# Attention's gate: the sigmoid's affine step on GpSimd instead of DVE, and the gate's product behind a unit's first table product

## The edit

`half`, the affine step that makes the sigmoid, becomes an instruction of GpSimd's list, one unit ahead of `grr`. DVE's `gate(u)` keeps the product alone and stands behind the first `mult` of unit u itself, no more behind the last `mult` of the unit before.

```diff
@@ -664,9 +664,7 @@
             def gate(u):
                 hp = u // 4
-                e.wait_ge(S["tnh"], u + 1)
-                e.tensor_scalar(out=TG[u % 3][:, :], in0=TG[u % 3][:, :], scalar1=0.5, scalar2=0.5, op0=ALU.mult, op1=ALU.add).then_inc(S["vg1"], 1)
-                e.wait_ge(S["vg1"], u + 1)
+                e.wait_ge(S["gts"], u + 1)
                 e.scalar_tensor_tensor(out=TG[u % 3][:, :], in0=PR[gbank[u]][:, :], scalar=cc(C_GA + hp), in1=TG[u % 3][:, :],
                                        op0=ALU.add, op1=ALU.mult).then_inc(S["vgt"], 1)
@@ -705,9 +703,9 @@
-            gate(0)
             for u in range(16):
                 mult(u, 0)
+                gate(u)
                 if u >= 2:
                     final(u - 2)
                 if u >= 1:
@@ -716,8 +714,6 @@
                 if u >= 1:
                     recip(u - 1, 1)
                 mult(u, 2)
-                if u < 15:
-                    gate(u + 1)
             final(14)
             recip(15, 0)
@@ -911,7 +907,15 @@
+            def half(u):
+
+                e.wait_ge(S["tnh"], u + 1)
+                e.tensor_scalar(out=TG[u % 3][:, :], in0=TG[u % 3][:, :], scalar1=0.5, scalar2=0.5, op0=ALU.mult, op1=ALU.add).then_inc(S["gts"], 1)
+
+            half(0)
             for u in range(16):
+                if u < 15:
+                    half(u + 1)
                 if u == 11:
                     e.wait_ge(S["ak"], 20)
                     loadw(1, win, 2048, "wqh")
```

More of the change, by code:

```diff
@@ L168, in build_nc @@
              "ini ipool der lbe lbs lb1 lb2 "
-             "av ak aq ag sc pv kev qev tnh exa exb exc tabx vva vg1 vgt mula mulb mulc rec fin gpr "
+             "av ak aq ag sc pv kev qev tnh exa exb exc tabx vva gts vgt mula mulb mulc rec fin gpr "
              "pz pq pvh pg pT pA pKV pO pSS pY0 pY1 "
```

## The program it belongs to

```python
h = jnp.einsum('btd,de->bte', x, w_in) + b_in
q_a, k_a, v_a, g_a, q_h, z_fwd, z_bwd, i_h, g_h = jnp.split(h, split_at, axis=-1)
o_a = neighbourhood_attention(heads_a(q_a), heads_a(k_a), heads_a(v_a), rpb)
o_a = o_a * jax.nn.silu(g_a)
...   # o_h: the recurrence over (q_h, z_fwd, z_bwd, i_h), gated by silu(g_h)
y = jnp.einsum('bte,ed->btd', jnp.concatenate([o_a, o_h], axis=-1), w_out) + b_out
r = (DEEPNORM_ALPHA * x + y).astype(jnp.float32)   # then LayerNorm
```

## Where the time went without the edit

| what | value |
|---|---|
| median of 3 runs | 754.71 us (754.44 to 755.28) |
| profiled execution, its own time | 755.58 us |
| its span, slowest core | 754.0 us (cores 747.3 to 754.0) |
| busy: PE, DVE, ACT, POOL | 537.6, 481.2, 387.4, 278.3 us |
| chain that ended last: DVE, PE, issue, ACT, POOL | 28%, 25%, 18%, 12%, 6% |
| L912 POOL, rb<-tg,rb, 16 times | mean 1850 ns |
| L698 DVE RECIPROCAL, 32 times | mean 1748 ns |
| L668 DVE, tg<-tg, 16 times | shortest 426, median 1486, longest 1493 ns |
| L670 DVE, tg<-pr,cst,tg, 16 times | median 751 ns |

### Its profile

One profiled execution on the slowest core, in us unless ns is written; L12 is line 12 of the kernel. 1 busy time (PEld: TensorE's weight loads), 2 busy tenths in 40 slices (PEclk: granted clock), 3 DMA queues, 4 the chain that ended last, 5 costly groups with the idle time before them and its releaser, 6 DMA issues.

```text
span 754.0 us, 12030 instructions; the slowest of 8 cores (747.3 to 754.0 us)
## 1 busy us (share of the span) xinstructions
PE 537.6 (71%) x3439; PEld 251.8 (33%) x3488; DVE 481.2 (64%) x855; ACT 387.4 (51%) x643; POOL 278.3 (37%) x246
## 2 busy tenths in 40 slices
PE   0698488888877667777767775667777767786682
PEld 0244244444433323333333332233333322333230
DVE  1131069999998755665666665568977667667363
ACT  1002276767664345555555555578955666654322
POOL 6000001222222221344444444245544456664548
PEclk9999889999998689999999988789998888789696
DMA  9999931212174800000000006301102211113123
GB/s 179 170 174 244 243 74 47 99 50 99 50 141 70 113 0 1 2 1 1 1 2 2 0 2 106 62 1 57 58 8 77 85 57 57 57 56 112 56 98 126
DMA packets 32416, 53.44 MB, mean 71 GB/s; under 512 B 1632, under 2 KB 26336, under 8 KB 32224
## 3 DMA queue, kind: packets, MB, share of 16 engines
q0 software_dynamic: 19808, 17.83, 16.9%
q1 hardware_dynamic: 12544, 34.84, 14.0%
HBM read 56.86 MB, written 8.39 MB: 87 GB/s over the span
## 4 chain that ended last, share of the span: by engine, by line
DVE 28%; PE 25%; issue 18%; ACT 12%; POOL 6%; DMA 6%; SPq 2%; DVEq 1%; ACTq 1%; POOLq 0%
PE pr L210 9%; PE pr L440 5%; DMA xt<-xT 5%; POOL s L952 3%; PE ps L210 3%; DVE rb L698 3%; PE pv L421 3%; DVE yr L795 3%; DVE y L751 3%; DVE p L690 2%; SPq L988 2%; DVE o L867 2%; DMA vx<-vt 2%; DVE p L684 2%; ACT lnb L605 2%
## 5 line engine op out<-in xcount | busy, mean ns | idle before, releaser
L210 PE MATMUL ps<-xt,w 128*128 128x512 bf16 x550 | 149.8, 416 | 3.3 <-issue 2.5
L939 POOL TENSOR_TENSOR x<-x,y 128x512 f32<-128x512 f32 x40 | 50.9, 1273 | 231.5 <-ACT x L594 231.5
L210 PE MATMUL pr<-w,xt 128*128 128x512 bf16 x343 | 87.9, 408 | 30.6 <-DMA w<-w_in 24.9
L210 PE MATMUL pr<-xt,w 128*128 128x512 bf16 x374 | 92.9, 395 | 5.8 <-DMA w<-w_in 4.2
L952 POOL TENSOR_SCALAR s<-yr,cm 128x128 bf16<-128x128 f32 x96 | 84.3, 893 | 12.1 <-DVE yr L795 12.1
L912 POOL TENSOR_TENSOR rb<-tg,rb 128x512 f32<-128x512 f32 x16 | 29.6, 1850 | 155.9 <-DVE rb L698 155.9
L210 PEld LDWEIGHTS ps<-xt,w 128*128 128x128 bf16 x576 | 57.1, 105 | 76.1 <-issue 26.9
L524 ACT ACTIVATE px<-ps 128x928 f32<-128x928 f32 (+1 forms) x48 | 46.2, 963 | 40.2 <-PE ps L266 33.1
L494 ACT ACTIVATE kx<-pr,cst 128x512 bf16<-128x512 f32 (+1 forms) x48 | 26.5, 615 | 69.7 <-PE pr L231 59.0
L210 PEld LDWEIGHTS pr<-w,xt 128*128 128x128 bf16 x352 | 35.2, 103 | 72.9 <-issue 41.4
L558 ACT ACTIVATE x<-y 128x512 f32<-128x512 f32 x32 | 20.1, 628 | 74.2 <-DVE y L766 73.9
(11 more groups left out here) (109 smaller groups left out, 1097.8 us busy)
## 6 DMA issues: line engine op xcount, KB each, us to landing
stg<-tab SPq DMA_DIRECT2D x12, 896.0 KB, 4.6
w<-w_in POOLq DMA_DIRECT2D x8, 1024.0 KB, 25.9
lnb<-xN SPq DMA_DIRECT2D x16, 512.0 KB, 3.4
out<-lnb SPq DMA_DIRECT2D x16, 512.0 KB, 2.6
vx<-vt SPq DMA_DIRECT2D x32, 160.0 KB, 12.2
xt<-xT POOLq DMA_DIRECT2D x4, 1024.0 KB, 37.1
xt<-xT POOLq DMA_DIRECT2D x4, 512.0 KB, 63.8
w<-w_out POOLq DMA_DIRECT2D x2, 1024.0 KB, 13.5
```

The lines of the kernel that those rows point to most:

```text
L210: ins = e.matmul(out, lhsT=lhs(k), rhs=rhs(k), start=(k == 0), stop=(k == 7))
L939: e.tensor_tensor(out=X[z % 2][:, 1:513], in0=X[z % 2][:, 1:513], in1=Y1[z % 2][:, :], op=ALU.subtract).then_inc(S["glf"], 1)
```

## Forecast, written ahead of the run

It took each 9.6 us attention unit as a loop: DVE's queue full, closed by the other engines. 754.7 + 7.8 (product moved) + 4.5 (later PSUM release) = 767.0 us; predicted 767 us, 760 to 773 in 8 of 10 cases.

## Measured

Slower: a run takes 1.9% more time than it did.

The change takes 768.06 us (median; 767.13 to 774.47) against 754.58 us for the kernel before, measured again beside it: a ratio of 1.0192 with a 95% interval of 1.0157 to 1.0227, some 13.5 us slower. In some executions the cores of one die show a lower granted clock of TensorE and take longer (in the 774.47 us 0.847 to 0.870 on cores 4 to 7, 0.889 to 0.895 on the others), so medians are compared, and rows are shown from cores at the higher clock. The profiled execution took 767.97 us, its longest span is 766.4 us (cores 761.0 to 766.4).

A forecast was written before the change was run, and what follows sets the result against it.

The forecast's parts named there:

- The gap between two units isn't DVE's to shorten: Between attention units: 2.4 us run through TensorE and ScalarE, so removing DVE's affine step gains 0.1 us at most.
- The product costs 0.65 us in each plain unit: Gate's product, moved behind the first table product where DVE never idles: about 0.65 us in 12 units, 7.8 us.
- The three units with two key blocks lose 1.5 us each through the PSUM buffer: Second key block gets the gate product's PSUM buffer later: 1.5 us in 3 units, 4.5 us.
- GpSimd's new instruction: Follows GpSimd's product in the freed gap and may hold the next table product a little; nothing put on it.
- The way to faster: Attention units: next first product starts earlier as DVE's work falls 1.6 us; 14 units of about 1 us, 741 us; faster 0.05.

## Review

### Why the prediction was right

It forecast 767 us, and 768.06 us was measured. The main cause of the loss is the new place of the gate's product, behind the first table product of its unit: with that move alone, and the affine step left on DVE, the kernel took 766.24 us (ratio 1.0173 against 1.0192 for the whole change), while with the affine step on GpSimd alone it took 755.16 us (1.0022).

- *The gap between two units isn't DVE's to shorten.* The prediction said that the 2.4 us from the last table product (`mult`) of one unit to the first of the next run through TensorE's last value product, the first scores and ScalarE's exponential, so taking the affine step away would gain 0.1 us at most. Right: the gap measures 2.41 us before and 2.42 us after, and the kernel before with the affine step left out altogether took 753.14 us beside 753.50. That the order on TensorE makes the larger part of the gap was shown by setting the first scores ahead of the last value product: the gap of the change fell to 1.08 us and the kernel took 751.10 us. The Trainium skill's page "PSUM — Partial Sum Buffer", § "Engine vs sequencer instructions", says that matmuls start and complete in program order; the trace agrees, since the next scores, at 191.21 us, follow the value product that had waited 0.91 us for DVE.
- *The product costs 0.65 us in each plain unit, since it moves to where DVE has no idle time.* Right: plain units, those that project one block of keys or none, went from 9.63 to 10.28 us. The count was off: it took 12 units, 7.8 us, and nine showed it (5.9 us), while two, 10 and 13, gave back 0.5 us of waits they had had.
- *The three units with two key blocks lose 1.5 us each through the PSUM buffer.* Right in mechanism, a little small: TensorE's second key block, which takes the buffer that the gate's product releases, waits 1.51 us for the product. (The prediction's own times for the release and for TensorE, 4.3 and 3.0 us, differ by only 1.3 us, so its 1.5 doesn't follow from them.) The units grew by 1.68, 1.66 and 2.02 us, 5.4 us for the predicted 4.5; in the first of them DVE's idle time ahead of the second table product rose from 1.13 to 2.14 us, and the product itself, 0.66 us, came on top. With the product put back at its old place in these three units alone the kernel took 763.02 us, not 768.06.
- *What it left out:* units 0 and 1, 3.5 us. The same release holds their query block, which is projected into the gate's buffer, and neither unit has the DVE work of later ones to hide that. Timeline of the change's core 0:

```profile
94.35 3.57 PE L210 MATMUL pr<-xt,w 128*128 128x512 bf16 x8 [1.65 <-DVE tg L668]
...
110.66 1.28 POOL L908 TENSOR_TENSOR rb<-tg,rb 128x512 f32<-128x512 f32 x1 [7.78 <-DVE rb L696]
...
110.84 2.13 DVE L688 TENSOR_TENSOR p<-px,t 128x992 bf16<-128x992 f32 x1 [0.40 <-ACT px L524]
```

In unit 0 the block waits 1.65 us. In unit 1 the delay reaches the last table product as 0.40 us of waiting, and by that GpSimd's product starts first and holds the table product for another 1.0 us (2.13 us for 1.13). Added up, 5.9, 5.4 and 3.5 us less 0.5 us are 14.2 us in the attention (by the traces, from 157.2 to 171.4 us on core 6), for the 12.3 us (7.8 and 4.5) forecast; the compared times differ by 13.5 us. That the sum came out 1 us from the result is partly luck: the plain units cost less than forecast, and that hides most of what units 0 and 1 cost.

Two points are left:

- *GpSimd's new instruction*, which it thought might hold the next table product a little, it put at nothing. Right: the attention's units take 171.4 us with it and 171.4 us with the product moved and the affine step left on DVE (medians of the cores).
- *The way to faster* asked for the next first product to start as much earlier as DVE has less to do. It didn't: the gap stayed at 2.4 us, and DVE's busy time fell by 19.7 us, while its idle time in front of the first and second table products rose from 8.5 to 43.0 us within the units.

### What to carry to other kernels

Before taking work off a busy engine, see what its next instruction would wait for at that place: here two instructions filled a 2.4 us wait set by two other engines, and removing one was worth nothing. Moving an instruction out of such a gap, into a stretch where its engine has no idle time, costs its length there in each turn (here 0.65 us), and what it releases (here a PSUM buffer used in turn by three kinds of blocks) comes later for everyone who waits for it. The lever was the order on the engine that made the gap: issuing the scores ahead of the value product that waits was worth about 7 us in the kernel before.

### What the runs showed of the hardware

DVE and GpSimd hold each other up instruction by instruction, and the profile shows this as a longer instruction, not as idle time. GpSimd's product of two SBUF tiles takes 1.27 us when it starts alone and 1.96 us when it starts behind a table product of DVE that reads two SBUF tiles; when GpSimd starts first, the table product takes 2.13 us instead of 1.13. The affine step on DVE took 0.43 us alone and 1.49 us behind GpSimd's product in the kernel before; on GpSimd it takes 0.61 us alone and 1.35 us behind DVE's table product. So most of the 20.6 us that DVE spent on the affine step was such waiting: 16 times 0.43 us would be 6.9 us (an estimate from these rows). The Trainium skill's page "SBUF — State Buffer", § "Who interferes with whom", says that the two engines share one pair of ports, which goes to whoever starts first for the whole instruction; these numbers agree to within 0.15 us. In the change, GpSimd's product started at 189.67 us beside a table product that ended at 190.50, and ended 1.13 us after that, against the 1.27 us that it takes alone.
